# Low halves of the layers' weight chunks: VectorE in place of GpSimd

**Trace summary.** How to read it: one execution, slowest core, us unless ns; L and a number is a source line. 1 busy time by engine, 2 the same in 40 slices (tenths; PEclk the granted TensorE clock), 3 DMA queues, 4 the chain that set the end, 5 groups by cost and what they waited for, 6 DMA issues and landing times. The chain is left out here.

```text
span 2981.1 us, 35997 instructions
## 1 busy us (share of the span) xinstructions
PE 2914.6 (98%) x13235; PEld 2300.6 (77%) x13235; DVE 1558.0 (52%) x2043; ACT 1276.2 (43%) x1892; POOL 485.3 (16%) x284
## 2 busy tenths in 40 slices
PE   7999999999999999999999999999999999999999
PEld 6787778888778786677777888887667777888887
DVE  3437668345764667656744551435645744553341
ACT  3556325334432446645543431234655554332221
POOL 5002310000100002211211222122211111222121
PEclk9999999999999999999999999999999999999999
DMA  7322213333323332222323333333222322333332
GB/s 188 93 71 69 59 54 96 96 95 99 99 84 104 93 93 66 55 71 82 97 71 92 92 99 97 94 99 99 55 60 77 107 71 78 97 95 99 95 96 92
DMA packets 468595, 263.04 MB, mean 88 GB/s; under 512 B 29674, under 2 KB 457564, under 8 KB 468448
## 3 DMA queue, kind: packets, MB, share of 16 engines
q1 hardware_dynamic: 462512, 250.09, 29.4%
q0 software_dynamic: 5936, 11.03, 1.4%
HBM read 253.70 MB, written 5.64 MB: 87 GB/s over the span
## 5 line engine op out<-in xcount | busy, mean ns | idle before, releaser
L778 POOL TENSOR_TENSOR wL<-wR,wH 128x1024 fp32r<-128x1024 f32 (+1 forms) x165 | 400.3, 2427 | 2280.3 <-ACT wH L740 2280.3
L740 ACT ACTIVATE wH<-wR 128x1024 fp32r<-128x1024 f32 (+3 forms) x472 | 489.0, 1036 | 415.9 <-DMA wR<-in_w_mlp_out_dram 193.2
L745 DVE TENSOR_TENSOR wL<-wR,wH 128x1024 fp32r<-128x1024 f32 (+2 forms) x307 | 372.1, 1212 | 406.8 <-ACT wH L740 383.4
L809 PE MATMUL ps<-uH,wH 128*128 128x512 f32 x1184 | 476.4, 402 | 0.0
L809 PE MATMUL ps<-uL,wH 128*128 128x512 f32 x1184 | 473.2, 400 | 0.0
L809 PE MATMUL ps<-uH,wL 128*128 128x512 f32 x1184 | 471.2, 398 | 0.0
L797 PE MATMUL ps<-uH,wH 128*128 128x512 f32 x976 | 386.1, 396 | 8.6 <-DVE wL L745 7.4
L797 PE MATMUL ps<-uH,wL 128*128 128x512 f32 x976 | 381.1, 390 | 0.0
L797 PE MATMUL ps<-uL,wH 128*128 128x512 f32 x976 | 380.9, 390 | 0.0
L797 PE MATMUL ps<-mH,wH 128*128 128x512 f32 x688 | 268.1, 390 | 2.1 <-DVE wL L745 2.1
L809 PEld LDWEIGHTS ps<-uH,wH 128*128 128x128 f32 x1184 | 223.2, 189 | 59.9 <-issue 15.8
(11 more groups left out here) (479 smaller groups left out, 4181.1 us busy)
## 6 DMA issues: line engine op xcount, KB each, us to landing
wR<-in_w_in_dram SPq DMA_DIRECT2D x182, 512.0 KB, 3.8
wR<-in_w_mlp_in_dram SPq DMA_DIRECT2D x64, 512.0 KB, 4.0
wR<-in_w_mlp_out_dram SPq DMA_DIRECT2D x64, 512.0 KB, 3.6
wR<-in_ffn_w_up_dram SPq DMA_DIRECT2D x44, 512.0 KB, 3.8
wR<-in_w_branch_dram SPq DMA_DIRECT2D x16, 512.0 KB, 3.5
wR<-in_w_out_dram SPq DMA_DIRECT2D x16, 512.0 KB, 3.7
wR<-in_ffn_w_down_dram SPq DMA_DIRECT2D x16, 384.0 KB, 3.2
wR<-in_ffn_w_down_dram SPq DMA_DIRECT2D x16, 320.0 KB, 3.0
```

Source lines behind the costliest of these rows:

```text
L740: st.f(st.e.activation(wH[:, slot, 0:n], wR[:, slot, 0:n], ACT.Copy), hi_ready, c + 1)
L745: st.f(st.e.tensor_tensor(wL[:, slot, 0:n], wR[:, slot, 0:n], wH[:, slot, 0:n].bitcast(F32), ALU.subtract), lo_ready, c + 1 if done is Non ...
L778: e.tensor_tensor(wL[:, slot, 0:n], wR[:, slot, 0:n], wH[:, slot, 0:n].bitcast(F32), ALU.subtract).then_inc(sem("lo_pool"), 1)
L809: ins = pe.matmul(o[:, :], w[:, k, :], x[:, k, :], start=s == 0, stop=s == 3 * KD - 1)
```

**Old kernel.**

| what | value |
|---|---|
| device time, median of 3 runs | 2983.71 us (2982.99 to 2983.94) |
| the profiled execution's own time | 2982.9 us |
| its span, first to last instruction | 2981.1 us |
| mean granted TensorE clock | 0.996 |
| PE busy | 2914.6 us |
| DVE busy | 1558.0 us |
| ACT busy | 1276.2 us |
| POOL busy | 485.3 us |

**Reference program.**

```
u = rms_norm(h)
proj = u @ w_in                  (dq dk dv | rq rk rv rg | gq gk gv | gates)
a = differential_attention(dq, dk, dv); r = retention(rq, rk, rv) * silu(rg); c = grouped_query_attention(gq, gk, gv)
h = h + (sum of sigmoid(gates) * (branch @ w_branch)) @ w_out
h = h + square(relu(rms_norm(h) @ w_mlp_in)) @ w_mlp_out
```

**Modification.** Outside of BESIDE, no chunk of a layer is GpSimd's any more. The counts by which TensorE and VectorE wait in loops follow: in a loop every chunk, not every other, is VectorE's.

```diff
 FIRST = ORDERS[1][0].base
-LAYER_CHUNKS = ORDERS[2][0].base - FIRST
...
 def by_pool(x):
-    if x < FIRST or x in BESIDE:
-        return x in BESIDE
-    place = (x - FIRST) % LAYER_CHUNKS
-    return place % 2 == (0 if place < len(TILES["g"]) else 1)
+    return x in BESIDE
...
         if x < CHUNKS and not by_pool(x):
-            low_at(st, (slot + AHEAD) % SLOTS, c + AHEAD, size_ahead(name, l), low_count(x) + i * (n // (1 if x < FIRST else 2)))
+            low_at(st, (slot + AHEAD) % SLOTS, c + AHEAD, size_ahead(name, l), low_count(x) + i * n)
...
-        pe.wait_ge(sem("lo_pool") if by_pool(x) else lo_ready, low_count(x) + i * (n // (1 if x < FIRST else 2)))
+        pe.wait_ge(sem("lo_pool") if by_pool(x) else lo_ready, low_count(x) + i * n)
         return slot
```

**Forecast.** TensorE, busy 98% of the span, was taken as the bound. Per layer -0.65 + 4.5 + 2.8 - 1.60 = 5.05, plus 0.3; two layers give 10.7 us, so 2994.4 us, range 2985.2 to 2999.

**After the run.** New time over old: 1.0024, so close to no change.

The changed kernel takes 2990.91 us (median of 10 runs, 2988.97 to 2991.89) against 2983.35 for the kernel before on the same chip: 7.56 us more, a ratio of 1.0024 with a 95% interval of [1.0015, 1.0034], that is 4.5 to 10.1 us. The forecast was 2994.4, 10.7 more on its own terms; the range 2985.2 to 2999.0 holds the result.

The account below looks back on a forecast made before the run.

Parts of the forecast that it names:

- Place 7: Differential tile 0's low half, at a layer's start: behind g tile 3's finishing on VectorE, TensorE resumes 4.5 us late.
- The clock: Behind the wait ahead of the first differential chunk: granted clock drops to 0.50, costing 2.8 us a layer.
- What takes it back: Before the second scores: TensorE's existing wait of 1.60 us goes, a gain of 1.60 us a layer.
- gv: At a layer's start: half of TensorE's 1.27 us wait for the second gv chunk's low half goes, 0.65 us gained a layer.
- The two small ones: Before the retention scores (0.2 us) and before the feed-forward part (0.1 us): added VectorE low halves cost 0.3 us a layer.
- The feed-forward and output parts: Low halves there are written three chunks ahead, 16 us, and VectorE has room: no change in time.
- rival 1: The stall ahead of the first differential chunk is there but the clock holds: 2988.8 us; chance 0.17.
- rival 2: VectorE gets its place-7 low half in before GpSimd starts place 8: stall of 1.8 us, 2985.7 us; chance 0.13.
- rival 3: Nothing is late, the added work sits in the blocks it replaces everywhere: 2980 to 2982.4 us; chance 0.07.

Follow-up runs that it names:

- The last kernel: Changed kernel with differential tile 0's low half early, tiles 4 and 1 on VectorE behind the first scores' reduction, places 45, 47, 81 back on GpSimd: 2977.98 us, 0.9984.

**Why the prediction was right, and where its sizes were off.**

- **The sign, the place and the mechanism held**: a wait at place 7, alone responsible for the loss, as the runs with it alone given back and alone moved show from both sides.
- **Place 7, +4.5**: measured +4.42 in both layers. The wait counted from the end of the rotations was put at 3.9 and is 3.87. The two parts hold as well: 2.45 us of lateness was the lower bound, and without GpSimd beside it TensorE came 2.54 us later than it would have.
- **The clock, +2.8**: the step that failed in size. The forecast took the cost from one row, the wait of 3.65 us in the earlier trace rows with 5.58 us of 0.50 behind it in the earlier trace rows. Behind the 3.87 us the clock was at 0.50 for only 3.41 us, costing 1.29 and 1.30. That the row itself was one of two outcomes shows in the first block: the same wait, 3.67 us in the profile after, was followed by 3.29 us of 0.50. The forecast had the smaller price in the earlier trace rows too (3.40 us, put at 1.7) and kept it for its range only: the low end of its own range, 2990, is that case with a little more absorbed, and it is the case that came. The 1.5 us a layer make 3.0 of the 4.1 us by which the sum of 10.7 stands above the traces' 6.6.
- **What takes it back, -1.60**: -2.43 and -2.19. The wait of 1.60 went whole, and 0.41 more went at the next turn, where the kernel before waits 0.17 for the values of line 3044; the forecast held those later waits to stay. The forecast's reason, that the exponentials come less late than TensorE, holds, but it left out why: place 7 takes over one of the two blocks that VectorE met at the end of g tile 4. Those two operations took 1.92 and 2.70 us before and take 1.96 and 0.69 after, so VectorE is done with them 2.1 us later (1172.07 against 1169.93), where TensorE comes to the first scores 6.1 us later (1171.65 against 1165.55). In the first layer 0.35 more goes near 1259 us. It goes with tile 0 given back too, so it is not the stall's; what makes it is open. This term is 1.4 us of the difference.
- **gv, -0.65**: -0.41 and -0.53. The wait shrank by 0.84, but place 4 in front of the first scaling cost 0.43 and 0.31 at the squares.
- **The two small ones, +0.3**: +0.31 and +0.44 net, though made of larger parts: +0.64 at the split and +0.41 at the first feed-forward product (up), put at 0.2 and 0.1, and -0.74 at the end of the first layer, for which the forecast had no term. VectorE's next-to-last operation there, beside a low half of GpSimd in the kernel before, took 1.52 us at 2046.76, and the matmul that adds up its result waited 0.50; now it takes 0.69, and the matmul does not wait.
- **The feed-forward and output parts, nothing**: from 1721.67 to 2039.00 us of the kernel before, no matmul's shift changes by a hundredth. VectorE's busy time in the stretch that the earlier trace rows shows with 8.99 is now 15.70, with TensorE at the same 223 matmuls:

```profile
1800.00:1850.00 50.00, 50.00 (x223) 41.40 (x222) 15.70 (x15) 9.55 (x9) 0.00 (x0) 1.00 0.32 95
```

- **The rivals.** The clock did not hold (rival 1), VectorE did not get in first (rival 2: GpSimd led by 0.6 us again), and something was late (rival 3). Rival 2 put its stall of 1.8 us between the 1.60 that dropped nothing and the 2.77 that did; the waits of 1.96 us show that the length alone does not settle it in between.
- **The Trainium skill**, Perfetto Trace Analysis, section "Optimizing Scalar/DVE Operations", doubted that moving work between GpSimd and VectorE helps; for the 132 moves other than place 7 the runs agree, less than 0.1 us by the shifts and a ratio of 1.0002. What the Trainium skill says in SBUF — State Buffer, section "SBUF: two separate sides", that the first to start keeps the shared ports for its whole instruction, agrees with 3.14 us beside GpSimd and 1.24 without. One row of the kernel before does not fit it: a VectorE operation (line 3258) that starts at 1428.39, 0.04 us ahead of GpSimd's low half at 1428.43, takes 2.97 us, and 0.75 at 1341.12.

**What to carry to other kernels.**

When work moves to an in-order engine, the question is less how much than behind what: look in that engine's program for the wait that would stand ahead of each moved piece, and ask whether the consumer comes before or after it. One of 67 pieces a layer stood behind a wait for the very engine that needed it, and made the whole loss; the same piece in front of that wait was free. An idle stretch that ends in a wait (3.20 us here) is room for work only if the work is placed ahead of the wait in the program.

**What was not expected of the hardware.**

The granted clock does not follow from the length of the wait alone. In the layers of the ten profiled executions, up to the program's last microseconds, no wait of TensorE of 1.71 us or less was followed by 0.50, and all four of 3.87 and 3.88 us were. Of the seven waits from 1.93 to 1.96 us, four were and three were not. Behind 1.96 us the clock fell in one layer and held in the other, and the next execution had it the other way round; behind 1.95 us at the second scores it fell in one kernel and held in another with the same instructions up to there. When it fell in the layers it stayed at 0.50 for 3.41 or 3.42 us and set TensorE back by 1.1 to 1.6 us before its next wait. So a wait on TensorE can have a second price that comes and goes with the execution. The last kernel, whose longest wait in the layers is 1.71 us, did not pay it there.
